# A feed-forward up projection whose two products on the same weights become one product of 512 columns

**Profile.** The page is one execution under the profiler, slowest core; times in us unless marked ns, Lnnn a source line. Parts: engine busy times, 40 slices in busy tenths (PEclk is TensorE's granted clock), DMA queues, the critical chain, the costliest instruction groups (busy, mean ns, idle before and its releaser), DMA issues. The chain is left out here.

```text
span 988.2 us, 15848 instructions
## 1 busy us (share of the span) xinstructions
PE 954.5 (97%) x6053; PEld 834.4 (84%) x6053; DVE 478.6 (48%) x1022; ACT 609.2 (62%) x1150; POOL 677.1 (69%) x538
## 2 busy tenths in 40 slices
PE   6999999999999999999998999999999999999998
PEld 5888768999999797888877799999997887788787
DVE  4734655444434545876844554444345231233652
ACT  7635668555455676977967764555566555775641
POOL 5986736857566686787778586657776964865664
PEclk9999999999999999999999999999999999999999
DMA  9684525775554657447456366565556538734221
GB/s 335 232 235 150 170 86 180 247 241 193 185 174 168 181 143 206 161 148 247 170 177 219 121 208 213 171 213 171 173 170 204 151 127 274 244 119 159 97 86 43
DMA packets 124952, 177.64 MB, mean 180 GB/s; under 512 B 13185, under 2 KB 86797, under 8 KB 124685
## 3 DMA queue, kind: packets, MB, share of 16 engines
q1 hardware_dynamic: 120701, 168.91, 52.4%
q10 hardware_dynamic: 4176, 7.71, 2.3%
HBM read 175.47 MB, written 5.24 MB: 183 GB/s over the span
## 5 line engine op out<-in xcount | busy, mean ns | idle before, releaser
L533 POOL TENSOR_TENSOR wlo<-raw,whi 128x512 fp32r<-128x512 f32 (+1 forms) x502 | 656.9, 1343 | 282.8 <-ACT whi L1254 266.8
L550 PE MATMUL PS<-Th,whi 128*128 128x256 f32 (+2 forms) x968 | 275.2, 285 | 0.8 <-DVE arena L1871 0.7
L552 PE MATMUL PS<-Th,wlo 128*128 128x256 f32 (+2 forms) x968 | 272.3, 282 | 0.0
L551 PE MATMUL PS<-Tl,whi 128*128 128x256 f32 (+2 forms) x968 | 272.3, 282 | 0.0
L1254 ACT ACTIVATE whi<-raw 128x1024 fp32r<-128x1024 f32 (+1 forms) x144 | 150.7, 1047 | 152.9 <-PE PS L552 113.7
L547 PE MATMUL PS<-whi,Th 128*128 128x512 f32 (+1 forms) x512 | 203.1, 397 | 10.1 <-DVE Tl L1848 7.3
L1871 DVE SCALAR_TENSOR_TENSOR arena<-PS,cols,arena 128x255 f32<-128x255 f32 (+1 forms) x272 | 118.6, 478 | 186.6 <-ACT arena L1388 160.9
L549 PE MATMUL PS<-whi,Tl 128*128 128x512 f32 (+1 forms) x512 | 197.1, 385 | 0.0
L548 PE MATMUL PS<-wlo,Th 128*128 128x512 f32 (+1 forms) x512 | 196.8, 384 | 0.0
L550 PEld LDWEIGHTS PS<-Th,whi 128*128 128x128 f32 (+2 forms) x968 | 184.0, 190 | 6.7 <-DVE arena L1871 3.1
L551 PEld LDWEIGHTS PS<-Tl,whi 128*128 128x128 f32 (+2 forms) x968 | 184.0, 190 | 1.8 <-issue 0.7
(11 more groups left out here) (250 smaller groups left out, 1034.6 us busy)
## 6 DMA issues: line engine op xcount, KB each, us to landing
raw<-in_ffn_w_up_dram SPq DMA_DIRECT2D x44, 1024.0 KB, 5.1
raw<-in_w_in_dram SPq DMA_DIRECT2D x23, 1024.0 KB, 5.3
raw<-in_ffn_w_down_dram SPq DMA_DIRECT2D x22, 1024.0 KB, 4.9
raw<-in_c_w_in_dram SPq DMA_DIRECT2D x16, 1024.0 KB, 5.3
raw<-in_ab_w_in_dram SPq DMA_DIRECT2D x14, 1024.0 KB, 7.4
raw<-in_c_w_out_dram SPq DMA_DIRECT2D x8, 1024.0 KB, 5.1
raw<-in_ab_w_out_dram SPq DMA_DIRECT2D x4, 1024.0 KB, 5.3
raw<-in_c_w_in_dram SPq DMA_DIRECT2D x8, 512.0 KB, 5.4
```

The costliest lines, as they stand in the source:

```text
L533: i = nc.gpsimd.tensor_tensor(lo_of(n)[:, c:e], raw[n % NRAW][:, c:e], hi_of(n)[:, c:e].bitcast(F32), ALU.subtract)
L550: mm(o, wh, ah, start=first, stop=False)
L551: mm(o, wh, al, start=False, stop=False)
L552: return mm(o, wl, ah, start=False, stop=last)
```

**Starting point.**

| what | value |
|---|---|
| median of 3 runs | 991.22 us |
| the profiled execution | 990.58 us, span 988.2 us |
| PE busy | 954.5 us (97%) |
| PEld busy | 834.4 us (84%) |
| DVE busy | 478.6 us (48%) |
| ACT busy | 609.2 us (62%) |
| POOL busy | 677.1 us (69%) |
| PE clock granted | 0.998 of full speed |
| feed-forward taps (DVE, both layers) | first at 161.8 us, last at 735.7 us of the span |

**Task.**

```python
def conv_geglu_ffn(hn, w_up, conv_w, conv_b, w_down):   # w_up (1024, 5632), w_down (2816, 1024)
    u = depthwise_conv_centered(hn @ w_up, conv_w, conv_b)
    gate, val = jnp.split(u, 2, axis=-1)
    return (jax.nn.gelu(gate, approximate=True) * val) @ w_down

x = x + rms_norm(conv_geglu_ffn(rms_norm(x, norm_ffn_pre[layer]), ...), norm_ffn_post[layer])
```

**Patch.**

`Th` and `Tl` become the two halves of one tensor `TT`, side by side for each k. In the up projection (all slots but the first G of each layer) the high weights are loaded once and multiply `Th` and `Tl` in one product of 512 columns, the low weights multiply `Th` in one of 256. The 512 columns fill a whole bank: each half of 128 channels has a bank of its own, G of every block uses banks 0 and 1, V banks 2 and 3. Columns 256 to 511 hold high weights times low tokens; ScalarE copies them to SBUF, VectorE adds them to columns 0 to 255 in the bank, and then the taps go as before. G(i) waits for the gate taps of block i-1 and V(i) for the value taps of block i-1, instead of block i-2. The first gate product moves to banks 0 and 1 and its transposes to bank 4.

```diff
@@ -158,8 +158,8 @@
         PS = ctx.enter_context(nc.psum_tensor("PS", [P, 8, 512], F32))
         x = sb("x", [P, NT, D])
         hn = sb("hn", [P, NT, D])
-        Th = sb("Th", [P, 16, S], F32R)
-        Tl = sb("Tl", [P, 16, S], F32R)
+        TT = sb("TT", [P, 16, 2, S], F32R)
+        Th, Tl = TT[:, :, 0, :], TT[:, :, 1, :]
         aTh = sb("aTh", [P, 2, 2, S], F32R)
         aTl = sb("aTl", [P, 2, 2, S], F32R)
         raw = [sb(f"raw{i}", [P, SLOT]) for i in range(NRAW)]
@@ -413,6 +413,10 @@
 
             return 6
 
+        def up_part(i, q):
+
+            return PS[:, q, 0:S] if i or q >= 2 else PS[:, 4, q * S:(q + 1) * S]
+
         def norm_bank(l):
 
             return 0 if l in (2, 4) else 4
@@ -594,6 +598,22 @@
                 if 1 in halves:
                     i.then_inc(*done("w_used", n))
 
+            def slot_wide(name, b0, mid=None):
+
+                n = slot_no[name]
+                pe.wait_ge(*(low_half(n) if n in halved else low(n)))
+                h, l = hi_of(n), lo_of(n)
+                for m in range(2):
+                    if mid and m:
+                        mid()
+                    for k in range(KD):
+                        if n in halved and m == 0 and k == KD // 2:
+                            pe.wait_ge(*low(n))
+                        c = k * 256 + m * P
+                        mm(PS[:, b0 + m, :], h[:, c:c + P], TT[:, k, :, :].rearrange("p a b -> p (a b)"), start=k == 0, stop=False)
+                        i = mm(PS[:, b0 + m, 0:S], l[:, c:c + P], Th[:, k, :], start=False, stop=k == KD - 1)
+                i.then_inc(*done("w_used", n))
+
             def slot_dn(name, ah, al, first, b0=4, mid=None, halves=(0, 1)):
 
                 n = slot_no[name]
@@ -705,7 +725,7 @@
                         if (t, k) == (1, 0):
                             tile_T(r, 1)
                         pe.wait_ge(*at("T_lo", (("n", r, t), k)))
-                        i = three(PS[:, 2 + t, 0:S], h[:, k * S:(k + 1) * S], w[:, k * S:(k + 1) * S],
+                        i = three(PS[:, t, 0:S], h[:, k * S:(k + 1) * S], w[:, k * S:(k + 1) * S],
                                   Th[:, k, t * P:(t + 1) * P], Tl[:, k, t * P:(t + 1) * P], k == 0, k == KD - 1, True)
                     i.then_inc(*(done("w_used", n) if t else done("f_g0", l)))
 
@@ -714,7 +734,7 @@
                 for m in range(2):
                     for t in range(NT):
                         pe.wait_ge(*at("f_g0c", (l, t)))
-                        i = tr(PS[:, 0, m * S + t * P:m * S + (t + 1) * P], fg0[:, t, m * P:(m + 1) * P], ident)
+                        i = tr(PS[:, 4, m * S + t * P:m * S + (t + 1) * P], fg0[:, t, m * P:(m + 1) * P], ident)
                 i.then_inc(*done("f_g0T", l))
 
             def first_ssd():
@@ -757,15 +777,16 @@
             def ffn(l):
                 for i in range(FI + 1):
                     if i < FI:
-                        if i >= 2:
-                            pe.wait_ge(*at("f_conv", (l, i - 2)))
                         if i == 1:
                             pe.wait_ge(*at("f_g0c", (l, 1)))
+                        elif i:
+                            pe.wait_ge(*at("f_cg", (l, i - 1)))
                         if i == 0:
                             first_gate(l)
                         else:
-                            slot_fm(("G", l, i), 2 * (i % 2))
-                        slot_fm(("V", l, i), 2 * (i % 2) + 1, mid=(lambda: gate_T(l)) if i == 0 else None)
+                            slot_wide(("G", l, i), 0)
+                            pe.wait_ge(*at("f_conv", (l, i - 1)))
+                        slot_wide(("V", l, i), 2, (lambda: gate_T(l)) if i == 0 else None)
                     tiles = lambda T, p: lambda k, t: T[:, p, k, t * P:(t + 1) * P]
                     for j in ffn_down(i):
                         if j < FI - 2:
@@ -1377,16 +1398,22 @@
                             if (i, q) == (0, 0):
                                 for t in range(NT):
                                     act.wait_ge(*(at("w_used", slot_no[("G", l, 0)]) if t else at("f_g0", l)))
-                                    act.activation(fg0[:, t, :], PS[:, 2 + t, 0:S], ACT.Copy).then_inc(*done("f_g0c", (l, t)))
+                                    act.activation(fg0[:, t, :], PS[:, t, 0:S], ACT.Copy).then_inc(*done("f_g0c", (l, t)))
                                 high(split_at(slot_no[("G", l, 0)], 3))
                                 act.wait_ge(*at("f_g0T", l))
                             elif q % 2 == 0:
-                                used(("GV"[q // 2], l, i))
-                            if q == 0 and i >= 2:
-                                act.wait_ge(*at("f_prod", (l, i - 2)))
+                                n = slot_no[("GV"[q // 2], l, i)]
+                                high(split_at(n, 2))
+                                act.wait_ge(*at("w_used", n))
+                                if q == 0 and i >= 2:
+                                    act.wait_ge(*at("f_prod", (l, i - 2)))
+                                act.activation(fac[i % 2][:, q:q + 2, :], PS[:, q:q + 2, S:2 * S], ACT.Copy)\
+                                    .then_inc(*done("f_low", (l, i, q // 2)))
+                                high(split_at(n, 3))
+                                act.wait_ge(*at("f_sum", (l, i, q // 2)))
                             j = (0, 1, 22, 23)[q] + 2 * i
                             act.activation(fac[i % 2][:, q, :],
-                                           PS[:, 2 * (i % 2) + q // 2, (q % 2) * S:(q % 2 + 1) * S], ACT.Identity,
+                                           up_part(i, q), ACT.Identity,
                                            scale=col(f"fw{l}1", j), bias=col(f"fb{l}", j)).then_inc(*done("f_ctr", (l, i, q)))
                         act.wait_ge(*at("f_cg", (l, i)))
                         act.activation(fac[i % 2][:, 0:2, :], fac[i % 2][:, 0:2, :], ACT.Gelu_apprx_tanh)\
@@ -1873,9 +1900,13 @@
             def ffn(l):
                 for i in range(FI):
                     p = i % 2
-                    bank = lambda q: PS[:, 2 * p + q // 2, (q % 2) * S:(q % 2 + 1) * S]
+                    bank = lambda q: up_part(i, q)
                     j = lambda q: (0, 1, 22, 23)[q] + 2 * i
                     for hv in range(2):
+                        if i or hv:
+                            o = PS[:, 2 * hv:2 * hv + 2, :]
+                            dve.wait_ge(*at("f_low", (l, i, hv)))
+                            tt(o[:, :, 0:S], o[:, :, 0:S], fac[p][:, 2 * hv:2 * hv + 2, :], ALU.add).then_inc(*done("f_sum", (l, i, hv)))
                         dve.wait_ge(*at("f_ctr", (l, i, 2 * hv + 1)))
                         for q in (2 * hv, 2 * hv + 1):
                             o = taps(fac[p][:, q, :], bank(q), col(f"fw{l}0", j(q)), -1)
```

**Outcome.** Change in run time: -0.27%.

| | before | after |
|---|---|---|
| median of 20 runs each | 991.67 us | 988.76 us (986.68 to 992.26) |
| ratio, 95% interval | | 0.9973 (0.9964 to 0.9982) |
| first feed-forward layer, in the profiled execution | 191.82 us | 190.61 us |
| second feed-forward layer | 191.81 us | 190.34 us |

A layer is counted here from the start of the product with its first gate weights (147.88 us before, 147.67 after) to the start of the first transpose behind it (339.69, 338.28; second layer 556.68 to 748.50 us before, 557.29 to 747.63 after). The two layers together became 2.68 us shorter, which is what the ratio gives: 0.0027 x 991.67 = 2.7 us.

A forecast was written before the change was run, and what follows sets the result against it. TensorE was taken to bound the feed-forward layers. From 991.2 us, 8.7 us of saved product time came off and 3 us of stalls and later layer ends were added: 985.5 us, 8 times in 10 between 981.5 and 990.5 us.

The forecast's parts named there:

- a cost of 3 us: Both feed-forward layers: stalls where no down slot lies between and later layer ends, about 1.5 us a layer, 3 us in all.
- That TensorE bounds the layers and a shorter row of products shortens the end: Feed-forward layers, 175 to 290 us: TensorE busy all 115 us, other engines partly idle; fewer product times shorten the end.
- The gain of 13 ns for each group of products, 8.7 us in all: Up slots: a group of three products falls from 0.36 to about 0.347 us; 672 groups save 8.7 us.
- The chain from a slot's end to its free bank, about 6 us, and stalls of 0.5 to 1 us where no down slot lies between: Copy 0.7, split 2.0, taps 1.0 and 1.9 us; only a 5.55 us slot covers V of block 1, G of block 10.
- The feared wait in every block: Rival: single banks stall TensorE 1 us in each of 20 blocks, about 1003 us; slower by over 0.2% had chance 0.12.
- The layer end, up to 0.7 us later: End of each layer: the last down slot waits for the last block's chain, up to 0.7 us later.

**Why the prediction was right in direction and too high in size.**

The change made the kernel 2.9 us faster by the medians (991.67 to 988.76 us, ratio 0.9973, 0.9964 to 0.9982); forecast were 985.5 us, 5.7 us faster. The median lies inside the range given, 981.5 to 990.5 us, but the move is not quite half of the one forecast (0.27% by the ratio, against 0.57%). The forecast was a gain of 8.7 us and a cost of 3 us; measured were a gain of about 4.5 us and a cost of about 1.9 us, 1.5 at the layer ends and 0.4 in the down slots. The main cause of the small result is the gain: a wide and a narrow product in turns take 353.1 ns, where 347 were forecast.

**That TensorE bounds the layers and a shorter row of products shortens the end: right.** It was busy for all 115 us of the stretch from 175 to 290 us before and after, at full clock. With the wide product undone for seven of the eight pieces of the model width, and banks, copy and addition left as changed, the kernel took 992.7 us, ratio to the kernel before 1.0016 (0.9992 to 1.0039): without the merge there is no gain. The two layers became 1.2 and 1.5 us shorter, and their sum is the whole measured gain.

**The gain of 13 ns for each group of products, 8.7 us in all: the step that failed, by its size.** A group is the high weights with both parts of the tokens and the low weights with the high part. The forecast added the distances of long runs of one width, 227 ns for 512 columns and 120 ns for 256. The changed kernel alternates the two widths, and there a wide and a narrow product take 353.1 ns, against 359.8 ns for the three narrow ones before: 6.7 ns gained, 672 x 6.7 = 4.5 us. This is the step that missed, and it was shown by order alone: with the same products arranged two wide and then two narrow, a group took 348.4 ns and the kernel 987.4 us, ratio 0.9946 (0.9932 to 0.9960); with eight and eight, 348.8 ns and 987.4 us, ratio 0.9946 (0.9916 to 0.9976). So 11 of the 13 ns can be had, by another order. In runs of eight the wide products start at 234 ns and settle at about 227 ns from the sixth on. The idea that each return to the wide form costs a fixed sum fell: eight and eight has a quarter of the returns of two and two, and its group was no cheaper. Why TensorE spaces them so isn't known from these runs.

The Trainium skill, in "TensorE: Matmul & The Clock Gate", section "Back-to-back issue gap", gives N / 2.4 + 2.5 ns as the gap of a single product of N columns at full clock, about 216 ns for 512 columns, and about 131 ns for 512 columns in a sustained stream of weight loads and products. An estimate from the first of these figures would put the merge at 2.5 ns a group, 1.7 us in all. The trace agrees with neither: settled runs, in which each product has its own load of float32r weights, have 226.7 and 120.0 ns, that is 13.3 ns over N / 2.4, so the measurement decides. The fixed part is larger here, and it moves with the neighbours.

**The chain from a slot's end to its free bank, about 6 us, and stalls of 0.5 to 1 us where no down slot lies between: a second miss, by its size.** The chain is the one forecast, but it is a little shorter and the slot a little longer (5.65 us, not 5.55), and no stall came. After the value slot of block 9 the chain was copy 0.60, split 1.9, two middle taps 1.0, four outer taps 1.8 us: the taps ended at 314.16 us, 5.4 us after the slot's end at 308.75, and TensorE came back to that bank at 314.41 us. It fits by a quarter of a microsecond. This is the value slot of block 10, which the prediction left out; the two that it named, the value slot of block 1 and the gate slot of block 10, fit as closely (taps done at 168.56 and 308.52 us, slots from 168.79 and 308.75 us). The feared wait in every block didn't come either.

**The layer end, up to 0.7 us later: close in size, but by another path.** It became 0.9 and 0.6 us longer. Named was the last block's own chain of activations; it came 0.6 us later, but nothing waited for it. TensorE waited for GpSimd's low parts of the last two down slots, 1.42 us between starts where it was 0.85 before. GpSimd's first piece waits out VectorE's low split of the down slot before, which stands behind the value chain of block 9. 0.40 of the 0.57 us are the copy and the addition in that chain, as the kernel with the narrow products back has 1.25 us; the rest is the shorter row, which reaches that point sooner while the chain doesn't. The first layer's other 0.3 us lie behind the last product, and no run explains them.

With VectorE's split cut to an eighth and the rest of it left out, the distance fell to 0.39 us, but the ends became only 0.2 us shorter each: VectorE's update of the residual stream came 1.06 us earlier, ran into a piece of GpSimd's and took 2.80 us in place of 1.94. Moving ScalarE's weight split ahead of its copy in the last block did nothing to the wait (1.42 and 1.45 us).

**Not in the sum at all:** the 16 down slots inside the layers take 0.4 us more together, 5.50 us where they took 5.47; with eight and eight products in the up slots they took 5.47 again, so their length too depends on the order of the products ahead of them.

**What to carry to other kernels.**

The distance between two TensorE products is a property of the sequence, not of the product: prices read in runs of one shape added up to too little for each of the three mixes tried here. Keep like shapes together; two and two was enough here, and it is a change of loop order only. When work is added to engines that have idle time, look for the places where the slack is smallest, the ends of a layer above all, and follow each chain there by itself, since the second one is hidden behind the first. A shorter row of products also shortens the time that every chain beside it has. And work that starts earlier can run into another engine's: of 1.03 us won in front of the last down slot, 0.2 were left at the layer's end.

**What the runs showed of the hardware.**

- Two products of 512 and 256 float32r columns, each with its own weight load, at the full 2.4 GHz, take 346.7 ns by the distances in settled runs, 353.1 ns alternating, 348.4 ns two and two, 348.8 ns eight and eight.
- GpSimd's subtraction of 128x512 elements takes 1.29 us alone, and 2.57 and 3.05 us where it starts while VectorE subtracts 128x2048 elements in SBUF; each time it ended 1.15 us after VectorE did. The other way round, VectorE's product of 128x512 elements took 1.84 us in place of 0.91 us when it started together with a GpSimd piece, and its update of the residual stream, also with two inputs in SBUF, 1.78 us in place of 0.74 us when it started 0.51 us after one. The Trainium skill, "SBUF — State Buffer", section "Who interferes with whom", says that a VectorE instruction with two SBUF inputs contends with a GpSimd instruction that reads SBUF. The traces agree, with these numbers.
- TensorE's granted clock fell from 2.4 to 1.2 GHz after stretches with idle time of TensorE in two of three cases looked at (8.6 us busy of the 10.4 us ahead of 532.9 us in the profile after, 8.6 of 10.4 ahead of 751.9 us before), and in the third, at 894.7 us after, although it had been busy for all 10.4 us; at 532.9 us the profile of before, with 9.0 us busy of the same 10.4, shows no fall. The same kind of work thus meets it in one execution and not in another. In the changed kernel nine executions with a mean granted clock of 0.998 took 986.7 to 988.4 us, and two with 0.993 took 992.2 and 992.3 us, more than the change is worth; so the parts of the layers were compared where the clock was full.
